# Handing three kinds of strided and paged loads to three DMA-issuing engines in one attention stage

## What was changed

SyncE fetches the strips' batches and nothing else of the pages. GpSimd fetches VectorE's page pairs, at places in its step loop that a new table `pair_fetch` sets, beside the tiles to be turned. ScalarE loads the residual halves and stores them: in the main steps right after `exp`, three steps behind the projection, in the tail at the end of each step. There its 11 weight loads stand ahead of them.

```diff
@@ -886,9 +886,9 @@
             pair_end.append(min(PAIRS, round(PAIRS * so_far / total)))
 
         pair_step = [next(i for i in range(STEPS + TAIL) if pair_end[i] > k) for k in range(PAIRS)]
-        fetch = [((pair_step[k - RING] if k >= RING else -1), 1, k) for k in range(PAIRS)]
-        fetch += [((strip_step[m - SRING] - 1 if m >= SRING else -1), 0, m) for m in range(BATCHES)]
-        fetch.sort()
+        pair_fetch = [[] for _ in range(STEPS + TAIL)]
+        for k in range(RING, PAIRS):
+            pair_fetch[min(pair_step[k - RING] + 1, pair_step[k] - 1)].append(k)
         assert all(pair_step[k + RING] > pair_step[k] for k in range(31, PAIRS, 32) if k + RING < PAIRS)
         copy_unit = {q: unit_of[i] if i < STEPS else UN for i, q in copy_at.items()}
         done_seq = 0
@@ -972,22 +972,13 @@
             for n in range(early):
                 stage_in(sp, n)
             sp.wait_ge(pages_in, 16)
-            number = lambda b, p: sp.value_load(pages[b:b + 1, p:p + 1], min_val=0, max_val=N_PHYS - 1)
-            for _, by_vector, k in fetch:
-                if by_vector:
-                    here = [number(k // 32, 2 * (k % 32) + j) for j in range(2)]
-                    if k >= RING:
-                        sp.wait_ge(added, k - RING + 1)
-                        if (k - RING) % 32 == 31:
-                            sp.wait_ge(turned, d_turn[(k - RING) // 32] + 1)
-                    for j in range(2):
-                        sp.dma_start(vpage[k % RING][:, j, :], io["cache_v"][bass.ds(here[j] * P, P), :]).then_inc(vp_in[k % RING], 16)
-                else:
-                    here = [number(SEQS + k // QUADS, 4 * (k % QUADS) + j) for j in range(4)]
-                    if k >= SRING:
-                        sp.wait_ge(stripped, k - SRING + 1)
-                    for j in range(4):
-                        sp.dma_start(spage[k % SRING][:, j, :], io["cache_v"][bass.ds(here[j] * P, P), :]).then_inc(sp_in[k % SRING], 16)
+            for m in range(BATCHES):
+                b, at = SEQS + m // QUADS, 4 * (m % QUADS)
+                here = [sp.value_load(pages[b:b + 1, at + j:at + j + 1], min_val=0, max_val=N_PHYS - 1) for j in range(4)]
+                if m >= SRING:
+                    sp.wait_ge(stripped, m - SRING + 1)
+                for j in range(4):
+                    sp.dma_start(spage[m % SRING][:, j, :], io["cache_v"][bass.ds(here[j] * P, P), :]).then_inc(sp_in[m % SRING], 16)
             sp.wait_ge(used, USED_ALL)
             sp.dma_start(keep["QT_x"][:], io["h1"][0:P, :]).then_inc(soon["x"], 16)
             sp.dma_start(KT[:, 3, 0:D], io["norm_g"][1, :].partition_broadcast(P)).then_inc(soon["g_row"], 16)
@@ -1044,32 +1035,29 @@
             def values_in(g):
                 pool.dma_start(V[:, 4 * g:4 * g + 4, :], io["v_prompt"][512 * g:512 * g + 512, :].rearrange("(t p) c -> p t c", p=P)).then_inc(v_in[g], 16)
 
-            def residual_in(y):
-                if y >= 2:
-                    pool.wait_ge(x_put[y % 2], 16 * (y // 2))
-                pool.dma_start(xh[y % 2][:], io["x_prompt"][(y // 2) * P:(y // 2 + 1) * P, 512 * (y % 2):512 * (y % 2) + 512]).then_inc(x_got[y % 2], 16)
-
-            def residual_out(y):
-                pool.wait_ge(h_ready, y + 1)
-                pool.dma_start(io["h1"][(y // 2) * P:(y // 2 + 1) * P, 512 * (y % 2):512 * (y % 2) + 512], xh[y % 2][:]).then_inc(x_put[y % 2], 16)
+            def pair_in(k):
+                b, at = k // 32, 2 * (k % 32)
+                here = [pool.value_load(pages[b:b + 1, at + j:at + j + 1], min_val=0, max_val=N_PHYS - 1) for j in range(2)]
+                if k >= RING:
+                    pool.wait_ge(added, k - RING + 1)
+                    if (k - RING) % 32 == 31:
+                        pool.wait_ge(turned, d_turn[(k - RING) // 32] + 1)
+                for j in range(2):
+                    pool.dma_start(vpage[k % RING][:, j, :], io["cache_v"][bass.ds(here[j] * P, P), :]).then_inc(vp_in[k % RING], 16)
 
             values_in(0)
-            residual_in(0)
-            residual_in(1)
+            pool.wait_ge(pages_in, 16)
+            for k in range(RING):
+                pair_in(k)
             got = early
             for i in range(STEPS + TAIL):
+                for k in pair_fetch[i]:
+                    pair_in(k)
                 while got < len(loads) and loads[got] < t_end[min(i + 3, STEPS + TAIL)]:
                     stage_in(pool, got)
                     got += 1
                 if i % 8 == 0 and 1 <= i // 8 < GR:
                     values_in(i // 8)
-                lag = 2 if i < STEPS else 0
-                for y in range(last_y[max(0, i - lag)] if i != STEPS else last_y[i - 2], last_y[i + 1 - lag] if i >= lag else 0):
-                    residual_out(y)
-                    if y + 2 < 2 * NT:
-                        residual_in(y + 2)
-            for r in range(2):
-                pool.wait_ge(x_put[r], 16 * NT)
 
         @block.scalar
         def _(act):
@@ -1125,12 +1113,30 @@
                 act.wait_ge(gated, copy_unit[q])
                 nc.scalar.activation(rc[:], Z[:], ACT.Copy).then_inc(strips_out, 1)
 
+            def residual_in(y):
+                if y >= 2:
+                    act.wait_ge(x_put[y % 2], 16 * (y // 2))
+                act.dma_start(xh[y % 2][:], io["x_prompt"][(y // 2) * P:(y // 2 + 1) * P, 512 * (y % 2):512 * (y % 2) + 512]).then_inc(x_got[y % 2], 16)
+
+            def residual_out(y):
+                act.wait_ge(h_ready, y + 1)
+                act.dma_start(io["h1"][(y // 2) * P:(y // 2 + 1) * P, 512 * (y % 2):512 * (y % 2) + 512], xh[y % 2][:]).then_inc(x_put[y % 2], 16)
+
+            def residuals(i, lag):
+                for y in range(last_y[max(0, i - lag)], last_y[max(0, i + 1 - lag)]):
+                    residual_out(y)
+                    if y + 2 < 2 * NT:
+                        residual_in(y + 2)
+
+            residual_in(0)
+            residual_in(1)
             for e in range(t_end[0]):
                 evacuate(e)
             for i in range(STEPS):
                 if i in copy_at:
                     strips(copy_at[i])
                 exp(i)
+                residuals(i, 3)
                 for e in range(t_end[i], t_end[i + 1]):
                     evacuate(e)
             for i in range(STEPS, STEPS + TAIL):
@@ -1144,6 +1150,12 @@
                         act.dma_start(V[:, 2 * k:2 * k + 2, :].rearrange("p t c -> p (t c)"), io["odd_w_in"][k * P:(k + 1) * P, 0:CW]).then_inc(soon["first"], 16)
                 if i in copy_at:
                     strips(copy_at[i])
+                if i == STEPS:
+                    for late in range(3):
+                        residuals(STEPS + late, 3)
+                residuals(i, 0)
+            for r in range(2):
+                act.wait_ge(x_put[r], 16 * NT)
             for e in range(t_end[STEPS + TAIL], TE):
                 evacuate(e)
 
```

## The program it belongs to

```python
def fox_sample(q, k, v, logf, kc, vc, lfc, page_table):          # 8 sequences, 64 pages of 128 rows each
    v_all = jnp.concatenate([vc[page_table].reshape(DB, past, H, Dh), v], 1)
    ...
    return fox_block(q, k_all, v_all, c[:, past:], c, past + jnp.arange(T), jnp.arange(past + T))

def even_mixer(h, g, w_in, ..., w_out, past):
    att = fox_prompt(q, k, v, logf) if past is None else fox_sample(q, k, v, logf, *past)
    ya = att.reshape(B, L, A_WIDTH) * jax.nn.silu(za)
    ...
    y = jnp.concatenate([ya, yb], -1) @ w_out
    return (h + y), (k, v, logf, vn)
```

## Baseline

| what | before |
|---|---|
| median of 3 executions | 3472.82 us (3467.99 to 3480.94) |
| profiled execution, its own time | 3482.83 us |
| profiled execution, span | 3481.1 us |
| TensorE busy over the span | 3191.4 us (92%) |
| VectorE busy | 1998.6 us (57%) |
| ScalarE busy | 821.0 us (24%) |
| TensorE busy, 1,100 to 1,900 us | 727.30 us of 800 us |
| VectorE busy, 1,100 to 1,900 us | 568.84 us of 800 us |
| TensorE busy, 1,934 to 1,994 us | 55.03 us of 60 us |
| VectorE busy, 1,934 to 1,994 us | 34.01 us of 60 us |

### Profiler output for the unedited kernel

The page is one execution under the profiler, slowest core; times in us unless marked ns, Lnnn a source line. Parts: engine busy times, 40 slices in busy tenths (PEclk is TensorE's granted clock), DMA queues, the critical chain, the costliest instruction groups (busy, mean ns, idle before and its releaser), DMA issues. The chain is left out here.

```text
span 3481.1 us, 43296 instructions
## 1 busy us (share of the span) xinstructions
PE 3191.4 (92%) x13969; PEld 1738.3 (50%) x13969; DVE 1998.6 (57%) x3047; ACT 821.0 (24%) x1538; POOL 154.6 (4%) x290
## 2 busy tenths in 40 slices
PE   2999999999868989999989889999999999996998
PEld 0444444444433333333332357766776677663443
DVE  1688797788755657677867514443444344433324
ACT  1111111101024123233224123232323232322222
POOL 0000000000021100000000000000000000000000
PEclk8999999999969999999999989999999999997999
DMA  5566666666554564655554620000000000015463
GB/s 203 174 185 204 192 201 199 192 204 200 169 167 156 180 219 153 207 176 168 184 182 153 221 110 13 17 19 12 12 24 12 12 12 24 12 7 140 151 210 122
DMA packets 233113, 452.19 MB, mean 130 GB/s; under 512 B 37689, under 2 KB 61241, under 8 KB 231914
## 3 DMA queue, kind: packets, MB, share of 16 engines
q1 hardware_dynamic: 192714, 371.70, 34.0%
q10 hardware_dynamic: 28816, 40.42, 3.5%
q0 software_dynamic: 11424, 38.28, 3.3%
HBM read 394.32 MB, written 55.98 MB: 129 GB/s over the span
## 5 line engine op out<-in xcount | busy, mean ns | idle before, releaser
L524 PE MATMUL ep_PJ<-ep_w,ep_xT 128*128 128x512 f32 x1792 | 782.5, 596 | 10.4 <-ACT ep_xT L384 10.4
L524 PEld LDWEIGHTS ep_PJ<-ep_w,ep_xT 128*128 128x128 f32 x1792 | 338.4, 191 | 420.0 <-issue 413.6
L1920 PE MATMUL mb_B<-ml_w_zo,mp_xT 128*128 128x512 f32 x1024 | 446.4, 594 | 0.0
L445 DVE TENSOR_TENSOR ep_kpage<-ep_kpage,ep_q_bc 128x1024 f32<-128x1024 f32 x256 | 311.4, 1217 | 131.9 <-DMA ep_kpage<-in_cache_k_dram 131.7
L453 DVE TENSOR_REDUCE g_scores<-ep_kpage 128x1024 f32 (+1 forms) x256 | 311.6, 1217 | 11.5 <-DVE ep_kpage L445 3.3
L1121 ACT ACTIVATE at_PT<-at_S,g_negc 128x512 f32<-128x512 f32 (+3 forms) x320 | 181.8, 619 | 544.1 <-PE at_S L1355 536.4
L1920 PEld LDWEIGHTS mb_B<-ml_w_zo,mp_xT 128*128 128x128 f32 x1024 | 192.4, 190 | 229.9 <-issue 229.3
L1172 DVE TENSOR_REDUCE g_after<-at_S 128x2 f32<-128x1024 f32 (+3 forms) x160 | 170.3, 1064 | 211.0 <-PE at_S L1327 124.9
L1933 PE MATMUL mb_B<-mp_xT,kv_V_first 128*128 128x128 f32 x2048 | 253.4, 290 | 0.0
L1933 PEld LDWEIGHTS mb_B<-mp_xT,kv_V_first 128*128 128x128 f32 x2048 | 250.9, 206 | 0.0
L2436 PE MATMUL mb_B<-kv_V_first,ml_w_zo 128*128 128x512 f32 x512 | 222.5, 593 | 0.0
(11 more groups left out here) (500 smaller groups left out, 3612.6 us busy)
## 6 DMA issues: line engine op xcount, KB each, us to landing
ep_kpage<-in_cache_k_dram SPq DMA_DIRECT2D x512, 256.0 KB, 3.0
at_spage<-in_cache_v_dram SPq DMA_DIRECT2D x256, 256.0 KB, 3.4
at_vpage<-in_cache_v_dram SPq DMA_DIRECT2D x256, 256.0 KB, 3.6
ep_w<-in_even_w_in_dram SPq DMA_DIRECT2D x8, 1796.0 KB, 23.1
ep_x<-in_x_prompt_dram SPq DMA_DIRECT2D x16, 512.0 KB
scratch_mix<-ep_mixed SPq DMA_DIRECT2D x16, 512.0 KB, 3.0
at_xh<-in_x_prompt_dram POOLq DMA_DIRECT2D x32, 256.0 KB, 3.9
at_stage<-scratch_mix POOLq DMA_DIRECT2D x32, 256.0 KB, 3.8
```

The costliest lines, as they stand in the source:

```text
L445: nc.vector.tensor_tensor(kpage[i][:], kpage[i][:], q_bc[r][:].unsqueeze(1).to_broadcast([P, 2, AW]), ALU.mult).then_inc(pr[i], 1)
L524: op = nc.tensor.matmul(BANK[name][:], xT[r][:, k, :], w[:, k, COL[name]:COL[name] + 512], start=k == 0, stop=k == KC - 1)
L1920: op = nc.tensor.matmul(B[banks[m]][:], xT[:, k, :], w_zo[:, k, col + 512 * m:col + 512 * m + 512], start=k == 0, stop=k == KC - 1)
```

## Measured

About level: a run takes 0.37% more time than it did.

The kernel is slower: 3488.25 us (median of 17) against 3476.01 us of the kernel before beside it (17 too), ratio 1.0037 with a 95% interval of 1.0026 to 1.0048. That is some 13 us, where 17 us less was forecast. The profiled execution took 3487.19 us with a span of 3485.6 us.

The account below looks back on a forecast made before the run. The prediction took TensorE to bound the stage and summed -30 us (strip waits) + 5 (ScalarE's store waits) + 8 (tail) = -17 us, from 3472.8 to 3456 us; range 3432 to 3484 us.

Parts of the forecast that it names:

- What bounds the stage: Attention stage, 1,100 to 1,900 us: TensorE bounds it, busy 727 of 800 us, VectorE 569.
- parting the fetches removes 30 of TensorE's 36.9 us: Main steps: a strip's batch leaves once the strip before is multiplied, removing about 30 us; VectorE's overlapping waits count nothing more.
- 5 us for ScalarE's store waits in the main steps: Main steps: ScalarE waits for a half's store before the next load; mostly hidden, 5 us given back in all.
- 8 us at the tail, because stores lie behind ScalarE's weight loads: Tail: first store lands near 1,958 us instead of 1,945, making the stage's end about 8 us later.
- 16 to 1,958: Tail, from 1,930 us on: engines 90% busy or more for 16 slices of 1.75 us, to about 1,958.
- not for 13: Tail: VectorE stands at a residual for some 13 us, its pages behind it, and can make up a little.
- the first term: Main steps: -30 us, from TensorE's waits for strip pages removed by parting the two kinds of fetches.

## Review

### Why the prediction was wrong

The kernel took some 13 us more instead of 17 less. The main cause: the 30 us that TensorE was to win from its waits for strip pages could not be had by another queue, as one buffer set them (36.9 us before, 40.8 after), so only costs were left. The largest of these is 5.6 us at the start of the tail, where SyncE's loads for the next layer now cross ScalarE's.

**What bounds the stage.** It named TensorE, and its waits for strip pages and VectorE's for pairs. Right for TensorE: with the strip fetches taken out, all but the first, the stage up to the tail was 64.5 us shorter.

**That parting the fetches removes 30 of TensorE's 36.9 us.** This step failed, and it is why the change had nothing to set against its costs. It took both waits for the effect of one shared order on SyncE. Only VectorE's was (44.9 us before, 2.8 after). TensorE's was the single strip buffer: the fetch already left 0.2 us after the strip's end in 55 of 63 cases before, the fetches that left late stood ahead of two of the 12 waits and were 2.5 us late together, and the waits were 40.8 us after the change. In the five kernels with parted fetches they were 38.7 to 50.7 us, in the two with the shared order 36.9 and 34.1; with the pairs on another queue a strip's page also landed later, 3.7 us after its issue (median) instead of 3.4. A second strip buffer was not tried. VectorE's 42 us brought little, because VectorE turned them into waiting for TensorE: its time ahead of the maxima, idle for TensorE's scores, rose from 210.5 to 255.5 us. TensorE waited 8.2 us less for VectorE, a gain for which the forecast had counted nothing.

**5 us for ScalarE's store waits in the main steps.** The mechanism was there: ScalarE stood 2 to 9 us at a store and TensorE's waits for the evacuations behind it rose from 5.9 us to 11.0, by the 5 us of the forecast. Issuing the store one step ahead of the next load took the rise away. As a cost in time it is not settled: the halves on ScalarE alone gave a ratio of 0.9997 (0.9985 to 1.0009), and the changed kernel, with store and load split in this way, stood at 1.0020 (1.0011 to 1.0030).

**8 us at the tail, because stores lie behind ScalarE's weight loads.** That the size was near (the tail grew by 5.5 us) was luck, for the cause was another. The profile of the kernel before has its DMA engines 90% busy in 15 slices of 1.75 us, to 1,956, and not in 16 to 1,958; this changes little. The store did land late, 18.9 us after its issue at 1,941.2, at 1,960. The Trainium skill, page "DMA: Bandwidth & Descriptors", section "Queues, rings and completion order", says that each DMA engine takes the descriptors of a ring in order, and these 18.9 us agree. But VectorE stood at the residual for 6.2 us and not for 13, caught up at 5.4 us a projection where TensorE's pace is 6.9, out of four banks filled ahead, and lost nothing by the last projections. With the first store still 14.3 us late and only SyncE's loads for the next layer held back, the tail was 50.9 us, as before. The mechanism is not nothing, though: with ScalarE's part put alone into the kernel before, VectorE did not catch up in full, TensorE waited 2.0 us for the last page sum, and the tail took 54.8 us.

**What was not foreseen: the engine set free starts its next work early.** SyncE, without the pairs, issued its loads for the next layer up to 45 us sooner: 1 MB and some small ones beside the 7 MB that ScalarE was issuing, and 0.5 MB behind them. This is the largest part of the loss: ScalarE's issuing ended at 1,941 instead of 1,935, a copy behind it came late, TensorE waited 2.15 us and ran the next projection for the most part at half clock, and 5.6 us of the stage's 12.6 were lost in one interval between residual adds (13.5 us against 7.9). All four kernels with these loads early show 13.5 to 13.9 us there, all four with them late 7.9. Holding them back alone took the ratio to the kernel before from 1.0037 (1.0026 to 1.0048) to 1.0001 (0.9987 to 1.0015). That is more than 5.6 us by the medians, but the traces give this cause no more. Holding back only the small packets, with all three loads of 512 KB early, left the ratio at 1.0033 (1.0020 to 1.0046), so large ones suffice for the loss.

**Second, also missed: GpSimd's order.** It issued pairs, with a wait for their buffer, ahead of the tiles to be turned. The last staged tile left at 1,918.9 instead of 1,846.0, and TensorE waited 6.4 us in 4 places for such tiles, 2.05 of them right before the tail. With the tiles issued first, SyncE's loads late and the store split from the load, the kernel took 0.9973 (0.9961 to 0.9986) of the time before, and no wait for such a tile was left. GpSimd's order alone was not put right in any run, so its share of the time is not measured. TensorE's idle time up to the tail was then what it was before (97.2 us against 98.5), and the gain lies in 17.2 us less at half clock, for which no run shows the reason.

So the sum was -30 + 5 + 8. In place of the first term strip waits grew by 3.9 us. The stage's loss of 12.6 us is near the 13 us of the two costs by luck: up to the tail strips (+3.9), evacuations (+5.1) and staged tiles (+6.4) stand against VectorE's 8.2 us, and the tail's 5.5 us came from SyncE's loads. The time, 3488.25 us, lies above the range.

### What to carry to other kernels

Before you credit a shared queue with a wait, look when the fetch left and when its buffer came free: if it left at once, another queue can't help, only another buffer or a shorter fetch. When a queue is relieved, list what its engine does next, and what that meets. Where an engine issues loads ahead of an operation that others wait for, look how much slack that operation has: here it had 2.0 us, and issuing that ended 6 us later used it up.

### What the runs showed of the hardware

- Issuing is not of fixed cost. ScalarE's third 1 MB load took 1.33 to 1.48 us to issue in the four kernels where SyncE's loads for the next layer came later, and 3.30 to 4.92 us in the four where SyncE had issued 1 to 1.5 MB of them in the 4 us before.
- A wait of TensorE costs more than its length: 40.8 us of waits taken away, with the fetches behind them, gave 64.5 us, the rest by 47.2 us less at half the clock (1.2 instead of 2.4 GHz).
- Single executions differ by this clock. In 25 executions of the kernel before, the shortest took 3473.40 us at a mean granted clock of 0.960, the longest 3491.61 at 0.956. In the traces, with ScalarE's part alone TensorE was idle 5.9 us longer up to the tail than in the kernel before and was still there 6.1 us sooner, with 76.1 us at half clock instead of 107.1. So a difference of some us between two single traces can be the clock's alone.
- Pairs from GpSimd's queue landed in 3.2 us (median) where from SyncE's they took 3.6, and the strips beside them in 3.7 instead of 3.4. The Trainium skill, page "Trainium Kernel Development and Optimization", section "Key Constraints", says that DMAs of the three issuing engines run on the same 16 DMA engines, so that issuing from several saves only issue time; that the strips landed 0.3 us later beside pairs from another queue agrees.
